# Summing the squares of a norm: additions on VectorE, or matmuls with a column of ones for every chunk

## The chip, the cores and the metric

The kernel runs on one core of one Trainium2 chip. The metric is the device time of one execution in microseconds. Each core has five engines with a queue of their own: TensorE (PE; its weight loads are listed as PEld), VectorE (DVE), ScalarE (ACT), GpSimd (POOL) and SyncE (SP), which issues most DMAs here. They meet at semaphores. Before the change three runs took 2233.70, 2236.44 and 2239.81 us; the median is 2236.44 us.

## The reference

Three transformer blocks run one after the other on 512 positions of 1024 features. The change touches the end of the third one:

```python
def rmsnorm_2(x, gain):
    xf = x.astype(jnp.float32)
    var = jnp.mean(xf * xf, axis=-1, keepdims=True)
    return (xf * lax.rsqrt(var + RMS_EPS) * gain.astype(jnp.float32)).astype(x.dtype)

def conv_ffn(h, w_up, conv_w, conv_b, w_down):
    up = h @ w_up
    ...
    gate, val = jnp.split(conv, 2, axis=-1)
    return (jax.nn.gelu(gate, approximate=True) * val) @ w_down

def second_block(...):
    h = rmsnorm_2(x, norm_mix_pre[l])
    ...
        merged = gate[:, :, 0] * y_a + gate[:, :, 1] * y_b + gate[:, :, 2] * y_c
        x = x + rmsnorm_2(merged @ w_out[l], norm_mix_post[l])
        h = rmsnorm_2(x, norm_ffn_pre[l])
        f = conv_ffn(h, ffn_w_up[l], ffn_conv_w[l], ffn_conv_b[l], ffn_w_down[l])
        x = x + rmsnorm_2(f, norm_ffn_post[l])
    return x
```

So there are three norms here: of the mixer's output (called `norm_post` in the kernel), of the input of the feed-forward (`norm_ffn2`), and of its output (`norm_last`). Each needs, for every position, the sum of squares over all 1024 features.

## The kernel before

**Layout.** Activations lie transposed: 128 features on the partitions, 512 positions along the row, eight chunks (`DC`) of 128 features. `h[:, c, :]` is chunk c. A sum over features is thus a sum over eight chunks and then over the 128 partitions.

**Products.** Each value is kept as a high and a low half; `product` (L787 to L791) makes one 128x128 by 128x512 product with three matmuls, high by high, high by low and low by high. Outputs go to four PSUM banks in turn, `stream.bank(g)`. Weights come in units through a ring of four slots (`SLOTS`). SyncE issues the DMA of a unit when the unit four places before it is freed, that is when TensorE has ended its last product of that unit; GpSimd then splits the unit into halves (`split`, L694 the high one, L696 the low one), and `split_ready` lets TensorE go on.

**A norm, before.** ScalarE squares chunk c (`square`, L1393), the first one into the buffer `SUMS[stage]` in SBUF, each other one into a PSUM bank. VectorE adds that bank to `SUMS[stage]` (`add_square`, L1864) and increments `sums_made`. After seven additions TensorE sums over the partitions (`norm_sum`, L766 to L772): four matmuls, one for each 128 positions, whose stationary operand is 128 columns of `SUMS` and whose moving operand is one column of ones. Then comes the factor: VectorE scales (L1869), ScalarE makes a first guess with Ln and Exp (L1385, L1387), VectorE refines it in three small steps (L1835, L1842, L1844), and TensorE spreads it over a row (`factor_row`, L783). ScalarE loads the activation table for Ln and Exp ahead of L1385.

**norm_post.** Eight output features of block_out are made: `together` makes the first two side by side over the input chunks as these become ready, `features` makes the other six one after the other. `post_norm` on ScalarE squares each output and copies it, scaled, to `o_post` (L1436). After the factor, VectorE multiplies it with the kept output and adds it to `h` (`post_update`, L1892 and L1899).

**norm_ffn2.** For each chunk of the new `h`, ScalarE makes the high half of the normalized input in two steps (`high`, L1400 and L1404) and then the square, and VectorE makes the low half (`low`, L1855). TensorE meanwhile multiplies each chunk with four weight units at once (`together(u, g, 4, ...)`), calls `norm_sum`, then `factor_row`. The factor is applied to the outputs, which is why these products need not wait for it. A loop over the other up-projections follows.

**norm_last.** The down-projections come in four pairs of output chunks, each made of three pieces of 8, 7 and 7 chunks of the hidden layer (`DOWN`); ScalarE squares each output as it is completed. Behind the last come `norm_sum` and `factor_row`, then sixteen VectorE operations, two for each chunk, which update `h`, and the output is stored.

## Time and profile before

| what | value |
|---|---|
| median of three runs | 2236.44 us |
| profiled execution, device time | 2237.02 us |
| its span, first to last instruction | 2235.3 us |
| TensorE busy | 2118.6 us, 95% |
| GpSimd busy | 1495.2 us, 67% |
| VectorE busy | 830.8 us, 37% |
| ScalarE busy | 491.6 us, 22% |
| share of TensorE in the chain that ended last | 88% |

The profile is of one execution. Its page gives busy times and groups of instructions; the trace behind it gives each instruction with its start and length, what the engine waited for, and TensorE's granted clock in any stretch, as a share of full speed (1.00 is 2.4 GHz, 0.50 is 1.2 GHz). The recorded length of a matmul is longer than its share of the stream, as matmuls overlap: what counts is from start to start.

### The profile page before, as it was taken

The page shows a single profiled execution, that of the slowest core. Times are in us where ns is not written, and L with a number is a line of the kernel's source. Part 1 is how long each engine was busy: PE and PEld are TensorE (multiplying, and loading weights), DVE is VectorE, ACT ScalarE, POOL GpSimd, SP SyncE. Part 2 cuts the span into 40 slices and gives each one's busy share as a digit, 9 for nine tenths or more (in the row PEclk, how much of TensorE's full clock was granted, in tenths as well). Part 3 has the DMA queues.
Part 4 walks back from the last instruction along what each step waited for, and adds up shares of the span by engine and source line. Part 5 has one row for each costly group of instructions (what it writes and reads, how often), then busy time and mean ns, then how long its engine had stood idle before and what let it go on. Part 6 is the DMA issues. An engine that isn't in the chain of part 4 may idle for free.

```text
span 2235.3 us, 25705 instructions
## 1 busy us (share of the span) xinstructions
PE 2118.6 (95%) x9829; PEld 1731.9 (77%) x9829; DVE 830.8 (37%) x1403; ACT 491.6 (22%) x954; POOL 1495.2 (67%) x797
## 2 busy tenths in 40 slices
PE   7999999999899978999999998999998988999996
PEld 5887888888787754888888887787886777888885
DVE  3342222211413777222221123665336325555302
ACT  5122111012321433211111133133111123222101
POOL 7787777788666200677777776653476874777773
PEclk9999999999999889999999999999999988999998
DMA  4222233333222000232333332211232321222332
GB/s 155 85 95 85 94 96 101 99 96 104 79 88 87 29 1 1 81 104 94 99 98 104 94 94 79 73 67 48 62 95 73 106 75 66 96 101 94 98 96 71
DMA packets 63781, 187.89 MB, mean 84 GB/s; under 512 B 6712, under 2 KB 16208, under 8 KB 63696
## 3 DMA queue, kind: packets, MB, share of 16 engines
q1 hardware_dynamic: 62496, 184.08, 25.7%
q10 hardware_dynamic: 1200, 2.63, 0.4%
q8 instruction: 58, 0.95, 0.2%
q14 instruction: 27, 0.22, 0.0%
HBM read 184.59 MB, written 2.10 MB: 84 GB/s over the span
## 4 chain that ended last, share of the span: by engine, by line
PE 88%; DVE 7%; POOL 2%; ACT 1%; issue 1%; DMA 1%; SPq 0%; DVEq 0%; ACTq 0%
PE stream_bank L789 27%; PE stream_bank L790 27%; PE stream_bank L791 27%; POOL s_ring_low L696 1%; PE work_bank L1100 1%; POOL s_ring_high L694 1%; PE work_bank L783 1%; PE work_bank L1306 1%; PE work_bank L1265 0%; PE work_bank L1041 0%; PE work_bank L1200 0%; PE work_bank L1090 0%; PE work_bank L771 0%; PE work_bank L1019 0%; PE work_bank L999 0%
## 5 line engine op out<-in xcount | busy, mean ns | idle before, releaser
L694 POOL TENSOR_TENSOR s_ring_high<-s_ring,s_zero 128x1024 fp32r<-128x1024 f32 (+2 forms) x362 | 656.6, 1814 | 674.2 <-DMA s_ring<-in_w_odd_out 168.9
L696 POOL TENSOR_TENSOR s_ring_low<-s_ring,s_ring_high 128x1024 fp32r<-128x1024 f32 (+2 forms) x362 | 829.0, 2290 | 28.4
L789 PE MATMUL stream_bank<-s_hn,s_ring_high 128*128 128x512 f32 x1672 | 658.7, 394 | 10.2 <-DVE s_hn L1855 3.8
L790 PE MATMUL stream_bank<-s_hn,s_ring_high 128*128 128x512 f32 x1672 | 654.2, 391 | 0.0
L791 PE MATMUL stream_bank<-s_hn,s_ring_low 128*128 128x512 f32 x1672 | 654.1, 391 | 0.0
L789 PEld LDWEIGHTS stream_bank<-s_hn,s_ring_high 128*128 128x128 f32 x1672 | 315.7, 189 | 78.7 <-issue 7.9
L791 PEld LDWEIGHTS stream_bank<-s_hn,s_ring_low 128*128 128x128 f32 x1672 | 315.4, 189 | 67.2
L790 PEld LDWEIGHTS stream_bank<-s_hn,s_ring_high 128*128 128x128 f32 x1672 | 315.9, 189 | 65.5
L789 PE MATMUL stream_bank<-s_act,s_ring_high 128*128 128x512 f32 x528 | 205.4, 389 | 0.0
L790 PE MATMUL stream_bank<-s_act,s_ring_high 128*128 128x512 f32 x528 | 205.4, 389 | 0.0
L791 PE MATMUL stream_bank<-s_act,s_ring_low 128*128 128x512 f32 x528 | 205.4, 389 | 0.0
L1978 DVE TENSOR_TENSOR s_tmp<-stream_bank,s_rstd_row 128x512 f32<-128x512 f32 x88 | 60.6, 691 | 294.2 <-PE stream_bank L791 282.0
L791 PEld LDWEIGHTS stream_bank<-s_act,s_ring_low 128*128 128x128 f32 x528 | 99.1, 188 | 20.7
L789 PEld LDWEIGHTS stream_bank<-s_act,s_ring_high 128*128 128x128 f32 x528 | 99.1, 188 | 20.6
L790 PEld LDWEIGHTS stream_bank<-s_act,s_ring_high 128*128 128x128 f32 x528 | 99.1, 188 | 20.4
L789 PE MATMUL stream_bank<-s_ring_high,s_hn 128*128 128x512 f32 x192 | 79.3, 413 | 30.4 <-POOL s_ring_low L696 15.2
L1400 ACT ACTIVATE work_bank<-s_h,s_cols 128x512 f32<-128x512 f32 x64 | 44.3, 692 | 288.3 <-DVE s_h L1875 265.2
L1875 DVE TENSOR_TENSOR s_h<-stream_bank,s_h 128x512 f32<-128x512 f32 x32 | 22.1, 690 | 205.7 <-PE stream_bank L791 205.7
L1864 DVE TENSOR_TENSOR s_arena<-work_bank,s_arena 128x512 f32<-128x512 f32 x56 | 38.4, 686 | 158.7 <-ACT work_bank L1393 158.7
L1501 ACT ACTIVATE s_act<-work_bank 128x512 f32 x44 | 26.4, 599 | 234.2 <-DVE work_bank L1982 234.2
L790 PE MATMUL stream_bank<-s_ring_low,s_hn 128*128 128x512 f32 x192 | 77.7, 405 | 0.0
L791 PE MATMUL stream_bank<-s_ring_high,s_hn 128*128 128x512 f32 x192 | 77.6, 404 | 0.0
(379 smaller groups left out, 2394.0 us busy)
## 6 DMA issues: line engine op xcount, KB each, us to landing
s_ring<-in_w_up SPq DMA_DIRECT2D x132, 512.0 KB, 3.5
s_ring<-in_w_down SPq DMA_DIRECT2D x24, 512.0 KB, 3.5
s_ring<-in_w_merge SPq DMA_DIRECT2D x24, 512.0 KB, 3.6
s_ring<-in_w_down SPq DMA_DIRECT2D x24, 448.0 KB, 3.3
s_ring<-in_w_ple SPq DMA_DIRECT2D x20, 512.0 KB, 3.5
s_ring<-in_w_odd SPq DMA_DIRECT2D x17, 512.0 KB, 3.5
s_ring<-in_w_even SPq DMA_DIRECT2D x16, 512.0 KB, 3.5
s_ring<-in_w_gla SPq DMA_DIRECT2D x13, 512.0 KB, 3.2
```

The lines of the kernel that those rows point to most:

```text
L694: nc.gpsimd.tensor_tensor(hi, ring[:, s, 0:n], zero[:].to_broadcast([P, n]), ALU.add).then_inc(w_high, 1)
L696: nc.gpsimd.tensor_tensor(ring_low[:, s, 0:n], ring[:, s, 0:n], hi.bitcast(F32), ALU.subtract).then_inc(split_ready[s], 1)
L783: mm = nc.tensor.matmul(work.bank(m + 1)[:, t * P:(t + 1) * P], rs_col[:, t:t + 1].to_broadcast([P, P]), ident[:], start=True, stop=True)
L789: nc.tensor.matmul(o, w(0), x(0), start=start, stop=False)
L790: nc.tensor.matmul(o, w(0), x(1), start=False, stop=False)
L791: return nc.tensor.matmul(o, w(1), x(0), start=False, stop=stop)
L1100: mm = nc.tensor.matmul(work.bank(m)[q:q + 64, j * P:T], v_m[:, j, head * 64:head * 64 + 64], pt[:, j, j * P:T], start=(j == 0), stop=True ...
L1306: mm = nc.tensor.matmul(work.bank(m)[:, c * P + 64 * e:c * P + 64 * e + 64], sprobT[:, c, e, 256 * s + b * P:256 * s + b * P + P], sv[:, i ...
L1400: steps.did(nc.scalar.activation(gained[:], h[:, c, :], ACT.Copy, scale=col(GAINS[stage], c)))
L1501: nc.scalar.activation(act[:, 0, bass.ds(2 * i + b, 1), :], work.banks[2 + b][:].unsqueeze(1), ACT.Copy).then_inc(act_high, 1)
L1864: nc.vector.tensor_tensor(SUMS[stage], work.bank(base[stage][2])[:], SUMS[stage], ALU.add).then_inc(sums_made, 1)
L1978: nc.vector.tensor_tensor(to, stream.bank(g + j)[:], rstd_row[:], ALU.mult).then_inc(stream.done[(g + j) % BANKS], 1)
```

## The change

For the three norms of the third block (`PE_SUMS`) VectorE adds nothing any more. ScalarE writes the square of every chunk to one of two buffers in SBUF, in turn. For every chunk TensorE does what it did once for each norm: four matmuls with the square as stationary operand (`norm_part`). They all add to the same four columns of a PSUM bank, so the sum over chunks is made there. The first clears the columns. `norm_part` waits for the chunk's square; all but the last increment `sums_made`, which now tells ScalarE that a buffer is free again.

Where the parts stand: in block_out, part 0 ahead of the third output and parts 1 to 6 behind the second product of outputs three to eight, part 7 at the end; in the feed-forward, part c behind the products of chunk c+1, and part 7 behind part 6; in the down-projections, parts 0 to 5 two at a time behind the first piece of the second, third and fourth pair, and parts 6 and 7 at the end.

```diff
--- before.py
+++ after.py
@@ -215,6 +215,7 @@
 GAINS = {"norm_mix0": "g_mix0", "norm_ffn0": "g_ffn0", "norm_ple0": "g_ple0", "norm_mix1": "g_mix1", "norm_ffn1": "g_ffn1",
          "norm_ple1": "g_ple1", "norm_mix2": "mix_pre", "norm_post": "mix_post", "norm_ffn2": "ffn_pre", "norm_last": "ffn_post"}
 
+PE_SUMS = ("norm_post", "norm_ffn2", "norm_last")
 BEFORE = {"norm_ffn0": "even_out", "norm_ple0": "ffn0", "norm_mix1": "ple0", "norm_ffn1": "odd_out",
           "norm_ple1": "ffn1", "norm_mix2": "ple1", "norm_post": "block_out", "norm_last": "convffn"}
 
@@ -356,8 +357,8 @@
         ple_p, at = region(A, DC, T)
         sums_ple, at = region(at, T)
         SUMS = {"norm_mix0": region(A, T)[0], "norm_ffn0": region(Y_END, T)[0], "norm_ple0": tmp[:, 2, :], "norm_mix1": sums_ple,
-                "norm_ffn1": region(Y_END, T)[0], "norm_ple1": tmp[:, 2, :], "norm_mix2": sums_ple, "norm_post": region(0, T)[0],
-                "norm_ffn2": region(A + 8 * T, T)[0], "norm_last": region(8 * T, T)[0]}
+                "norm_ffn1": region(Y_END, T)[0], "norm_ple1": tmp[:, 2, :], "norm_mix2": sums_ple, "norm_post": region(0, 2, T)[0],
+                "norm_ffn2": region(A + 8 * T, 2, T)[0], "norm_last": region(8 * T, 2, T)[0]}
 
 
         ws, at = region(Y_END, 8, P)
@@ -771,6 +772,17 @@
                     mm = nc.tensor.matmul(work.bank(m)[:, t:t + 1], SUMS[stage][:, t * P:(t + 1) * P], ones[:, 0:1], start=True, stop=True)
                 mm.then_inc(work.full[m % BANKS], 1)
 
+            def norm_part(stage, c):
+
+                m = base[stage][2]
+                if c == 0:
+                    work.wait_free(pe, m)
+                pe.wait_ge(sq_ready, DC * norm_no[stage] + c + 1)
+                for t in range(NT):
+                    mm = nc.tensor.matmul(work.bank(m)[:, t:t + 1], SUMS[stage][:, c % 2, t * P:(t + 1) * P], ones[:, 0:1],
+                                          start=(c == 0 and t == 0), stop=(c == DC - 1), skip_group_check=True)
+                mm.then_inc(*((sums_made, 1) if c < DC - 1 else (work.full[m % BANKS], 1)))
+
             def factor_row(stage):
 
                 m = base[stage][2]
@@ -800,11 +812,13 @@
             def in_order(k):
                 pass
 
-            def feature_out(u, g, x, order=range(DC), wait_x=in_order, more=0):
+            def feature_out(u, g, x, order=range(DC), wait_x=in_order, more=0, beside=None):
 
                 wait_unit(pe, u, more)
                 for i, k in enumerate(order):
                     wait_x(k)
+                    if beside and i == 2:
+                        beside()
                     mm = product(stream.bank(g)[:], weight(u, k * P), lambda p: x(k, p), i == 0, i == len(order) - 1)
                 mm.then_inc(stream.full[g % BANKS], 1)
 
@@ -813,7 +827,7 @@
                     stream.wait_free(pe, g + i)
                     feature_out(u + i, g + i, x, order)
 
-            def together(u, g, n, x, wait_x, order=range(DC)):
+            def together(u, g, n, x, wait_x, order=range(DC), beside=None):
 
                 for i in range(n):
                     stream.wait_free(pe, g + i)
@@ -825,6 +839,8 @@
                         mm = product(stream.bank(g + i)[:], weight(u + i, k * P), lambda p: x(k, p), j == 0, j == DC - 1)
                         if j == DC - 1:
                             mm.then_inc(stream.full[(g + i) % BANKS], 1)
+                    if beside and j:
+                        beside(j - 1)
 
             def token_part(u, g, i, wait_x=in_order):
 
@@ -902,8 +918,12 @@
             def ffn(stage, norm_stage, ahead):
 
                 u, g, _ = base[stage]
-                together(u, g, ahead, hn_in, hn_wait(norm_stage))
-                norm_sum(norm_stage)
+                if norm_stage == "norm_ffn2":
+                    together(u, g, ahead, hn_in, hn_wait(norm_stage), beside=lambda c: norm_part(norm_stage, c))
+                    norm_part(norm_stage, DC - 1)
+                else:
+                    together(u, g, ahead, hn_in, hn_wait(norm_stage))
+                    norm_sum(norm_stage)
                 features(u + ahead, g + ahead, max(3 - ahead, 0))
                 factor_row(norm_stage)
                 features(u + 3, g + 3, 1 if ahead < 4 else 0)
@@ -929,6 +949,9 @@
                             mm.then_inc(stream.full[n % BANKS] if part == len(DOWN) - 1 else down_half, 1)
                             u += 1
                         k0 += size
+                        if stage == "convffn" and pair_no and part == 0:
+                            for b in range(2):
+                                norm_part("norm_last", 2 * pair_no - 2 + b)
 
             def ple(stage, norm_stage, layer):
                 u, g, _ = base[stage]
@@ -1346,7 +1369,11 @@
                 u, g, _ = base["block_out"]
                 merged_in = lambda k, p: merged[:, p, k, :]
                 together(u, g, 2, merged_in, lambda k: pe.wait_ge(y_ready, 4 + k + 1))
-                features(u + 2, g + 2, 6, merged_in)
+                for i in range(2, DC):
+                    stream.wait_free(pe, g + i)
+                    if i == 2:
+                        norm_part("norm_post", 0)
+                    feature_out(u + i, g + i, merged_in, beside=lambda: norm_part("norm_post", i - 1))
 
             pe.wait_ge(consts_ready, 3)
             even_in()
@@ -1367,10 +1394,11 @@
             pool_map()
             merge(2)
             block_out()
-            norm_sum("norm_post")
+            norm_part("norm_post", DC - 1)
             factor_row("norm_post")
             ffn("convffn", "norm_ffn2", 4)
-            norm_sum("norm_last")
+            for c in range(DC - 2, DC):
+                norm_part("norm_last", c)
             factor_row("norm_last")
 
         @block.scalar
@@ -1390,7 +1418,10 @@
 
                 if c >= 2:
                     scalar.wait_ge(sums_made, (DC - 1) * norm_no[stage] + c - 1)
-                nc.scalar.activation(work.bank(base[stage][2])[:] if c else SUMS[stage], src, ACT.Square).then_inc(sq_ready, 1)
+                to = work.bank(base[stage][2])[:] if c else SUMS[stage]
+                if stage in PE_SUMS:
+                    to = SUMS[stage][:, c % 2, :]
+                nc.scalar.activation(to, src, ACT.Square).then_inc(sq_ready, 1)
 
             def high(stage, c, may_write=None):
 
@@ -2596,19 +2627,14 @@
             merge(1)
             pool_map()
             merge(2)
-            for c in range(DC):
-                add_square("norm_post", c)
             norm_scale("norm_post")
             post_update("norm_post", o_post, 0)
             for c in range(DC):
                 if c + 1 < DC:
                     post_update("norm_post", o_post, c + 1)
                 low("norm_ffn2", c)
-                add_square("norm_ffn2", c)
             norm_scale("norm_ffn2")
             convffn()
-            for c in range(DC):
-                add_square("norm_last", c)
             norm_scale("norm_last")
             for c in range(DC):
                 post_update("norm_last", o_last, c)
```

How the change moves instructions is shown at three places. The first is TensorE in block_out, third output. `s_merged` is block_out's input and `s_arena` holds the squares. Before:

```order
L789 MATMUL stream_bank1<-s_merged_59,s_ring_high 128x512 [waits split_ready2,stream_done1]
L790 MATMUL stream_bank1<-s_merged_59,s_ring_high 128x512
L791 MATMUL stream_bank1<-s_merged_59,s_ring_low_49 128x512
L789 MATMUL stream_bank1<-s_merged_59,s_ring_high 128x512
L790 MATMUL stream_bank1<-s_merged_59,s_ring_high 128x512
L791 MATMUL stream_bank1<-s_merged_59,s_ring_low_49 128x512
```

And now, where the lines of `product` are L801 to L803:

```order
L801 MATMUL stream_bank1<-s_merged_59,s_ring_high 128x512 [waits split_ready2,stream_done1]
L802 MATMUL stream_bank1<-s_merged_59,s_ring_high 128x512
L803 MATMUL stream_bank1<-s_merged_59,s_ring_low_49 128x512
L801 MATMUL stream_bank1<-s_merged_59,s_ring_high 128x512
L802 MATMUL stream_bank1<-s_merged_59,s_ring_high 128x512
L803 MATMUL stream_bank1<-s_merged_59,s_ring_low_49 128x512
L782 MATMUL work_bank1<-s_ones,s_arena 128x1 [waits sq_ready]
L782 MATMUL work_bank1<-s_ones,s_arena 128x1 x3
L801 MATMUL stream_bank1<-s_merged_59,s_ring_high 128x512
```

The four matmuls of a part now stand inside an output's products and wait for a square. The second place is TensorE at the end of the first four up-projections. Before:

```order
L789 MATMUL stream_bank0<-s_hn_50,s_ring_high 128x512 [waits hn_ready]
L790 MATMUL stream_bank0<-s_hn_50,s_ring_high 128x512
L791 MATMUL stream_bank0<-s_hn_50,s_ring_low_49 128x512
L771 MATMUL work_bank3<-s_ones,s_arena 128x1 [waits sums_made]
L771 MATMUL work_bank3<-s_ones,s_arena 128x1 x3
L783 MATMUL work_bank0<-s_ident,s_rs_col 128x128 [waits hn_ready,rstd_ready]
```

And now:

```order
L801 MATMUL stream_bank0<-s_hn_50,s_ring_high 128x512 [waits hn_ready]
L802 MATMUL stream_bank0<-s_hn_50,s_ring_high 128x512
L803 MATMUL stream_bank0<-s_hn_50,s_ring_low_49 128x512
L782 MATMUL work_bank3<-s_ones,s_arena 128x1 [waits sq_ready]
L782 MATMUL work_bank3<-s_ones,s_arena 128x1 x3
L782 MATMUL work_bank3<-s_ones,s_arena 128x1 [waits sq_ready]
L782 MATMUL work_bank3<-s_ones,s_arena 128x1 x3
L795 MATMUL work_bank0<-s_ident,s_rs_col 128x128 [waits hn_ready,rstd_ready]
```

Parts 6 and 7 stand next to each other where the one set stood. The third place is VectorE while it prepares the chunks of the feed-forward's input. Before:

```order
L1899 TENSOR_TENSOR s_h<-work_bank1,s_h 128x512 [waits dve_steps]
L1855 TENSOR_TENSOR s_hn_50<-work_bank0,s_hn_50 128x512 [waits hi_made]
L1864 TENSOR_TENSOR s_arena<-work_bank3,s_arena 128x512 [waits sums_made,sq_ready]
L1892 TENSOR_TENSOR work_bank1<-s_arena,work_bank2 128x512 [waits h_updated]
L1899 TENSOR_TENSOR s_h<-work_bank1,s_h 128x512 [waits dve_steps]
```

And now:

```order
L1930 TENSOR_TENSOR s_h<-work_bank1,s_h 128x512 [waits dve_steps]
L1886 TENSOR_TENSOR s_hn_50<-work_bank0,s_hn_50 128x512 [waits hi_made]
L1923 TENSOR_TENSOR work_bank1<-s_arena,work_bank2 128x512 [waits h_updated]
L1930 TENSOR_TENSOR s_h<-work_bank1,s_h 128x512 [waits dve_steps]
L1886 TENSOR_TENSOR s_hn_50<-work_bank0,s_hn_50 128x512 [waits hi_made]
```

The addition between the low half of one chunk and the update of the next is gone, and with it a wait for ScalarE.

## Rows read from the trace of the kernel before

**Rows 1.** Page, part 1: busy us (share of the span) xinstructions.

```profile
PE 2118.6 (95%) x9829; PEld 1731.9 (77%) x9829; DVE 830.8 (37%) x1403; ACT 491.6 (22%) x954; POOL 1495.2 (67%) x797
```

**Rows 2.** Busy time by stretch: stretch, length, each engine's busy us, clock, DMA.

```profile
1786.00:1829.40 43.40, 42.98 (x189) 35.41 (x189) 4.84 (x7) 8.41 (x15) 36.38 (x19) 1.00 0.27 93
1884.00:2080.00 196.00, 196.00 (x866) 162.38 (x865) 107.65 (x153) 50.31 (x76) 153.12 (x73) 1.00 0.29 96
2080.00:2215.00 135.00, 135.00 (x597) 111.72 (x596) 15.33 (x22) 13.54 (x22) 96.66 (x49) 1.00 0.27 86
```

**Rows 3.** Timeline of PE around two norm sums: start, length, line, tiles.

```profile
31.11 0.39 PE L791 MATMUL stream_bank<-s_ring_high,s_hn 128*128 128x512 f32 x1
...
33.83 0.39 PE L791 MATMUL stream_bank<-s_ring_high,s_hn 128*128 128x512 f32 x1
...
34.87 0.49 PE L789 MATMUL stream_bank<-s_ring_high,s_hn 128*128 128x512 f32 x1
...
37.50 0.39 PE L791 MATMUL stream_bank<-s_ring_high,s_hn 128*128 128x512 f32 x1
...
1376.76 0.39 PE L791 MATMUL stream_bank<-s_ring_high,s_hn 128*128 128x512 f32 x1
...
1380.43 0.39 PE L791 MATMUL stream_bank<-s_ring_high,s_hn 128*128 128x512 f32 x1
```

**Rows 4.** Timeline behind the last product of block_out, all engines.

```profile
1829.17 0.39 PE L791 MATMUL stream_bank<-s_merged,s_ring_low 128*128 128x512 f32 x1
...
1829.59 0.58 ACT L1393 ACTIVATE work_bank<-stream_bank 128x512 f32<-128x512 f32 x1 [4.26 <-PE stream_bank L791]
...
1830.21 0.69 DVE L1864 TENSOR_TENSOR s_arena<-work_bank,s_arena 128x512 f32<-128x512 f32 x1 [4.75 <-ACT work_bank L1393]
1830.79 1.28 ACT L1438 ACT_TABLE_LOAD   x1
...
1830.95 1.05 PE L771 MATMUL work_bank<-s_ones,s_arena 128*128 128x1 f32 x8 [1.40 <-DVE s_arena L1864]
...
1832.24 0.20 ACT L1385 ACTIVATE s_ln_ms<-s_ms 128x4 f32<-128x4 f32 x1 [0.17 <-DVE s_ms L1869]
...
1832.75 1.89 POOL L694 TENSOR_TENSOR s_ring_high<-s_ring,s_zero 128x1024 fp32r<-128x1024 f32 x1 [1.07 <-DMA s_ring<-in_w_up]
1832.91 1.75 DVE L1842 SCALAR_TENSOR_TENSOR s_rt<-s_rt,s_ms 128x4 f32<-128x4 f32 x1
```

**Rows 5.** Busy time by stretch, at the start of the up-projections.

```profile
1840.70:1846.40 5.70, 5.65 (x13) 4.45 (x14) 5.51 (x9) 4.57 (x8) 0.00 (x0) 0.50 0.00 0
```

**Rows 6.** Timeline behind the first four up-projections.

```profile
1866.98 1.89 POOL L694 TENSOR_TENSOR s_ring_high<-s_ring,s_zero 128x1024 fp32r<-128x1024 f32 x1 [29.92 <-DMA s_ring<-in_w_up]
1867.03 1.86 DVE L1835 TENSOR_TENSOR s_rt<-s_rs 128x4 f32<-128x4 f32 x1 [0.51 <-ACT s_rs L1387]
...
1869.12 2.19 DVE L1844 SCALAR_TENSOR_TENSOR s_rs_col<-s_rt,s_rs 128x4 f32<-128x4 f32 x1
```

**Rows 7.** Timeline of ACT and DVE preparing a chunk of the feed-forward's input.

```profile
1840.70 0.69 ACT L1400 ACTIVATE work_bank<-s_h,s_cols 128x512 f32<-128x512 f32 x1 [0.30 <-DVE s_hn L1855]
...
1841.42 0.60 ACT L1404 ACTIVATE s_hn<-work_bank 128x512 fp32r<-128x512 f32 x1
...
1841.91 0.60 ACT L1393 ACTIVATE work_bank<-s_h 128x512 f32<-128x512 f32 x1
1842.05 0.69 DVE L1855 TENSOR_TENSOR s_hn<-work_bank,s_hn 128x512 fp32r<-128x512 f32 x1
```

**Rows 8.** Timeline behind the last product of the kernel.

```profile
2214.91 0.39 PE L791 MATMUL stream_bank<-s_act,s_ring_low 128*128 128x512 f32 x1
...
2216.53 1.28 ACT L1438 ACT_TABLE_LOAD   x1
2216.70 0.97 PEld L771 LDWEIGHTS work_bank<-s_ones,s_arena 128*128 128x128 f32 x8 [1.82 <-DVE s_arena L1864]
...
2217.99 0.21 ACT L1385 ACTIVATE s_ln_ms<-s_ms 128x4 f32<-128x4 f32 x1 [0.17 <-DVE s_ms L1869]
```

## The prediction

> **What bounds the kernel now.** I read the page's first rows for the bound, then the stretches of the third block, then the timeline around the places where its norms stand between matmuls. TensorE is busy for 95% of the span [rows 1]. In the third block that is literal: through block_out, the up-projections and the down-projections there are three long stretches in which TensorE's busy time equals the stretch, except for 0.4 us at the start of the first [rows 2]. Two of them, 196 us and 135 us, have 100% at full granted clock. So anything that is put into TensorE's stream there adds its whole price, and anything that is taken from VectorE there gives nothing: VectorE is busy for 15.33 of 135 us in the last of them.
>
> TensorE idles in this part at three places only, where a norm must be finished: behind block_out, behind the first four up-projections, and at the end. The edit can only gain there, so each is followed link by link.
>
> **What a part costs on TensorE.** The change sums each chunk's squares by four matmuls with the squares as stationary operand and one column of ones as moving operand. Before, one such set of four closes each norm; in fp32 each matmul is two passes, so the trace shows x8. The other blocks have seven such sets in the middle of an unbroken stream, which is just what the change inserts. In the first of them [rows 3] the product before starts at 33.83, the next at 34.87 and the twelfth after it at 37.50: 3.67 us. The twelve starts up to 33.83 took 2.72 us (from 31.11). **The price of one part in the stream is 3.67 - 2.72 = 0.95 us.** The last of the seven shows the same 3.67 (1376.76 to 1380.43), and so do the five between. Only 1.04 us lies between the products on either side of the set, 0.81 us more than the usual 0.23; the rest comes from the products behind it, which start a little further apart. Where two parts stand next to each other, the second pays only its passes. Of the 0.81 us the first pass is almost free, since its weights are loaded early, and the other seven take 0.11 us each; behind another part all eight cost that, 0.89 us. I take 0.95 and 0.89; the bounds are 0 (all hidden) and 1.3 (the 1.05 us that the set took standing alone [rows 4], plus one product's slot of 0.23).
>
> Here the Trainium skill speaks against my price: its page "TensorE: Matmul & The Clock Gate", in "Seeing it yourself" and the lines ahead of it, has a floor of about 25 ns between starts of small matmuls. Eight passes would then be an estimated 0.2 us by that page, and twenty parts 4 us. The same page's section "LDWEIGHTS (loading the stationary operand)" gives the column count over 1.2 in ns, 107 ns for 128 columns, and eight of these are an estimated 0.85 us. The 0.81 us of [rows 3] agrees with the second: the weight load sets the pace.
>
> **Count and place.**
>
> 1. *block_out.* Eight parts where one set stood; the last answers to the old one, so seven are added: one ahead of the third feature, six after the second product of features 3 to 8. 7 x 0.95 = 6.65 us. The first has a wait of its own: chunk 0 ends only three matmuls before chunk 1, so TensorE comes to it 0.91 us after chunk 0's last product has started. The square ends 1.00 us after that (1829.17 to 1829.59 and 0.58, [rows 4]), and 0.05 passes to TensorE. With the lost early weight load that is 0.15 to 0.3 us; I take 0.2. Parts 1 to 6 come 1.35 us and more after the chunk is complete and wait for nothing. **+6.85 us.**
>
> 2. *The gap behind block_out.* Before: square 0.58 us (L1393), addition 0.69 us (L1864), set of matmuls at 1830.95, first step of the factor on ScalarE at 1832.24 (L1385) [rows 4]. Without the addition the matmuls start 0.73 us earlier. But ScalarE has a table load in its queue from 1830.79 to 1832.07, ahead of L1385. L1385 started 0.17 us behind it, waiting for VectorE; now the table load is the last to end, and of 0.73 us only about 0.15 are left. Even that is taken away: L1842, with both inputs in SBUF, started at 1832.91 while GpSimd's split L694 ran (1832.75 and 1.89 us), and took 1.75 us, though it handles four columns: it ended with the split. At 0.15 us earlier it starts at 1832.76, again at or behind the split, or L1844 behind it does; either way the pair ends with the split at 1834.66. The split's start hangs on the DMA issued when block_out's last unit is freed, so it shifts with TensorE. **0 us**; if the transfer lands some 0.3 us later, L1844 gets through first and 1.8 us are won, and nothing is lost at worst. The idle time before the up-projections stays, so the clock falls as before.
>
> 3. *First four up-projections.* Here too seven parts are added; the last two stand next to each other: 6 x 0.95 + 0.89 = 6.6 us. The first comes after 24 products, 8 us after the start; the low clock lasts 5.7 us [rows 5], so all run at full clock. Then comes the gap, and it absorbs one. Before, the last product of the first of the four outputs frees a unit, and GpSimd's split starts at 1866.98. L1835 of the factor starts 0.05 us later and is held for 1.86 us; L1844, at 1869.12, is held for 2.19 us by the next split and ends at 1871.31 [rows 6]. Now L1835 comes 0.9 us later relative to those splits, since the seventh part stands behind that product. It is held by the first split for 0.9 us instead of 1.86, L1842 slips in between as before, and L1844 ends with the second split as before. So 6 x 0.95 = **+5.7 us**.
>
> A new wait: ScalarE's square of chunk c needs the part of chunk c-2, since there are two buffers for squares. The part stands behind chunk c-1's twelve products, and the preparation of chunk c+1 (L1400, L1404, L1855) is queued behind that square. From the end of that part TensorE has chunk c and the next part before it wants chunk c+1: 2.72 + 0.95 = 3.67 us. The chain is 0.05 + 0.60 + 0.72 + 0.63 + 0.74 = 2.75 us [rows 7]. The 0.9 us of slack hides it, and if the chain took over 3.67 us, TensorE would wait at five chunks. The removed additions leave VectorE free, which is worth nothing, as TensorE had no wait here.
>
> 4. *Down-projections.* Three times two parts behind the first piece (eight chunks of the hidden layer) of pairs 2, 3 and 4: 3 x (0.95 + 0.89) = **+5.5 us**. Their squares are 10 us old by then, and the weights have slack: TensorE waits for none in [rows 2].
>
> 5. *The end.* Part 6 begins where TensorE fell idle and takes 0.9 us; part 7 starts at about +1.1 us behind the last product instead of 1.79 us (2214.91 to 2216.70). But the table load runs to 2217.81 and L1385 started at 2217.99 [rows 8], so again only 0.15 us comes through: **-0.15 us**. The sixteen closing operations on VectorE are unchanged.
>
> Sum: 6.85 + 0 + 5.7 + 5.5 - 0.15 = 17.9 us, on a span of 2235.3. The profiled execution took 2237.02 us (1.7 us outside the span), which makes 2254.9; against the median, 0.6 us lower, it would be 2254.3. Single runs lie 6 us apart. I forecast 2254.9 us.
>
> **Rivals.**
>
> *The parts hide* (4%). If the weight loads of the squares lay wholly under the neighbouring products, as the products' own do (0.19 us within 0.23), price 0 would leave 0.2 - 0.15 us: 2237 us, and 2241 with a few tenths each. This is the side that is not slower; it decides once a part is below 6.7 / 19 = 0.35 us. [rows 3] speaks against it seven times, and nothing in the edit differs from those sets but the accumulation.
>
> *Dearer parts or the new wait shows* (13%). At the bound of 1.3 us a part, 20 x 0.35 adds 7: 2262 us. If square and preparation took 4.5 us instead of 2.75, five waits of 0.8 us add 4: 2259 us. For it: it is a wait that was not there. Against it: the rows of its links.
>
> *The norm's critical chain gains what was meant* (2%). With both table loads out of the way and no splits in the way, 0.6 + 1.7 us behind block_out, 3.7 us (the two holds of [rows 6], less what the steps take by themselves) behind the up-projections and 0.6 us at the end would come back: 2248 us, still slower. To become faster than before it would need free parts too: 2230 us, 1%.
>
> **How the numbers follow.** Forecast 80%, between 2250 and 2258: its own unknowns are the hold by the splits (-1.8 and +1 us; L1835 missed its split by 0.05 us at one gap and escaped it by 0.03 us at the other, so before could have come out 2 us otherwise too), where the clock rises again (half a microsecond or two, three times), and 2 to 3 us of spread. Taking in part of the dearer cases, the range is 2249 to 2260. About 0.3% (6.7 us) is what a measurement of this kernel can tell from none: slower 95%, same 4%, faster 1%.
>
> **What would show it.** In the new trace: x8 rows of the new line in block_out and the down-projections, with 3.67 us over the twelve starts around each; no wait for ScalarE longer than 0.3 us before them; the four up-projections 6.6 us longer; the factor's L1385 right behind the table load at both outer gaps; the last two norm chains no more than 0.2 us shorter. I am wrong if the starts around a part are 2.9 us apart, or if TensorE waits for the normalized chunks 3 to 7.

## The result and the profile after

| | before | after |
|---|---|---|
| runs shown before the change | 2233.70, 2236.44, 2239.81 us | |
| median of the comparison | 2235.07 us (2233.2 to 2239.81, 4 runs) | 2254.64 us (2251.1 to 2254.68, 4 runs) |
| profiled execution, its span | 2237.02, 2235.3 us | 2254.66, 2252.9 us |

The ratio is 1.0079 with a 95% interval of 1.0067 to 1.0091: the kernel became slower, by 17.7 us going by the ratio. The two medians are 19.6 us apart; single runs of one kernel lie 6 us apart, and ratio and medians need not agree to a microsecond or two. Differences in us below are worked out from the ratios. The first part of the page, as in [rows 1]:

```profile
PE 2138.6 (95%) x9997; PEld 1750.7 (78%) x9997; DVE 820.4 (36%) x1382; ACT 492.1 (22%) x954; POOL 1494.6 (66%) x797
```

TensorE has 168 instructions more and 20.0 us more busy time; VectorE has 21 fewer and 10.4 us less. The stretches of [rows 2] in the kernel after (stretch, length, busy us of PE, PEld, DVE, ACT and POOL, clock, DMA share, GB/s), with the start of the up-projections [rows 5] as the second:

```profile
1788.90:1839.10 50.20, 49.95 (x245) 41.57 (x245) 0.54 (x1) 8.14 (x14) 37.25 (x19) 1.00 0.22 77
...
1848.50:1853.10 4.60, 4.60 (x11) 3.63 (x12) 4.29 (x7) 3.04 (x5) 0.00 (x0) 0.50 0.01 4
...
1900.00:2100.00 200.00, 200.00 (x884) 165.59 (x883) 108.70 (x155) 51.60 (x78) 158.53 (x74) 1.00 0.29 96
...
2115.00:2233.70 118.70, 118.70 (x549) 99.07 (x548) 0.00 (x0) 8.24 (x14) 79.54 (x41) 1.00 0.27 81
```

TensorE is still busy all the time in the three long stretches, but for 0.25 us in the first. In the last one VectorE now does nothing at all, 0.00 of 118.70 us, and that is worth nothing. Timeline of PE around the parts of block_out, the first, the second, and the product with which the spacing of twelve ends:

```profile
1799.10 0.39 PE L803 MATMUL stream_bank<-s_merged,s_ring_low 128*128 128x512 f32 x1
...
1799.65 1.02 PE L782 MATMUL work_bank<-s_ones,s_arena 128*128 128x1 f32 x8 [0.16 <-ACT s_arena L1424]
...
1808.13 0.39 PE L803 MATMUL stream_bank<-s_merged,s_ring_low 128*128 128x512 f32 x1
1808.36 0.95 PE L782 MATMUL work_bank<-s_ones,s_arena 128*128 128x1 f32 x8
1809.17 0.49 PE L801 MATMUL stream_bank<-s_merged,s_ring_high 128*128 128x512 f32 x1
...
1811.81 0.39 PE L803 MATMUL stream_bank<-s_merged,s_ring_low 128*128 128x512 f32 x1
```

Behind the second part: 1808.13 to 1811.81 is 3.68 us, less 2.72, so 0.96. Part 0 has the only wait in block_out's parts: it starts 0.55 us behind the product ahead of it, where the others start 0.23 us behind. A pair in the down-projections, on PE:

```profile
2149.14 0.39 PE L803 MATMUL stream_bank<-s_act,s_ring_low 128*128 128x512 f32 x1
2149.36 1.84 PE L782 MATMUL work_bank<-s_ones,s_arena 128*128 128x1 f32 x16
...
2153.70 0.39 PE L803 MATMUL stream_bank<-s_act,s_ring_low 128*128 128x512 f32 x1
```

4.56 us less 2.72 is 1.84 us for two parts. What PE waited for from 1788 us on (engine, line, releaser: us in total, times, longest) has no new entry but the last:

```profile
PE work_bank L795 <- DVE s_rs_col L1875: 7.9, 3, 4.2
PE stream_bank L801 <- DVE s_hn L1886: 3.8, 1, 3.8
...
PE work_bank L782 <- ACT s_arena L1424: 0.8, 2, 0.7
```

The three places where a norm must be finished. First the timeline behind block_out, to be laid beside [rows 4]:

```profile
1838.74 0.39 PE L803 MATMUL stream_bank<-s_merged,s_ring_low 128*128 128x512 f32 x1
...
1839.82 1.05 PE L782 MATMUL work_bank<-s_ones,s_arena 128*128 128x1 f32 x8 [0.69 <-ACT s_arena L1424]
...
1840.36 1.28 ACT L1469 ACT_TABLE_LOAD   x1
1841.65 0.20 ACT L1413 ACTIVATE s_ln_ms<-s_ms 128x4 f32<-128x4 f32 x1
...
1842.53 0.16 DVE L1875 SCALAR_TENSOR_TENSOR s_rs_col<-s_rt,s_rs 128x4 f32<-128x4 f32 x1
...
1842.80 1.89 POOL L695 TENSOR_TENSOR s_ring_high<-s_ring,s_zero 128x1024 fp32r<-128x1024 f32 x1 [2.57 <-DMA s_ring<-in_w_up]
```

The first step of the factor, L1413 (L1385 before), stands directly behind the table load. This time the last step of the refinement (L1875) started 0.27 us ahead of GpSimd's split and was through 0.11 us ahead of it. Then the timeline behind the first four up-projections [rows 6]:

```profile
1879.87 1.89 POOL L695 TENSOR_TENSOR s_ring_high<-s_ring,s_zero 128x1024 fp32r<-128x1024 f32 x1 [32.75 <-DMA s_ring<-in_w_up]
...
1880.79 0.99 DVE L1866 TENSOR_TENSOR s_rt<-s_rs 128x4 f32<-128x4 f32 x1 [0.51 <-ACT s_rs L1415]
...
1882.00 2.19 DVE L1875 SCALAR_TENSOR_TENSOR s_rs_col<-s_rt,s_rs 128x4 f32<-128x4 f32 x1
...
1884.25 2.08 PE L795 MATMUL work_bank<-s_ident,s_rs_col 128*128 128x128 f32 x8 [4.17 <-DVE s_rs_col L1875]
```

L1866 and L1875 are the old L1835 and L1844. And the end of the kernel [rows 8]:

```profile
2233.55 0.39 PE L803 MATMUL stream_bank<-s_act,s_ring_low 128*128 128x512 f32 x1
...
2236.47 0.20 ACT L1413 ACTIVATE s_ln_ms<-s_ms 128x4 f32<-128x4 f32 x1
...
2237.55 1.16 PE L795 MATMUL work_bank<-s_ident,s_rs_col 128*128 128x128 f32 x8 [1.87 <-DVE s_rs_col L1875]
```

Where the 17.6 us between the two spans come from, each from the starts of the same products in both traces:

| stretch | measured | forecast |
|---|---|---|
| unchanged code, up to a product at the start of block_out (1784.45 to 1786.91) | +2.5 | 0 |
| block_out, rest up to its last product (1829.17 to 1838.74) | +7.1 | +6.85 |
| gap to the factor's matmul (5.74 to 4.00) | -1.7 | 0 |
| from there to the first up-projection (5.84 to 5.75) | -0.1 | 0 |
| up-projections to the next factor's matmul (30.62 to 35.76) | +5.1 | +5.7 |
| from there to the last product (343.54 to 349.30) | +5.8 | +5.5 |
| gap at the end (4.16 to 4.00) | -0.2 | -0.15 |
| behind the last factor's matmul | -0.9 | 0 |

### The profile page after: what moved, and what is told of

It is laid out like the page before. It is cut to its first block, busy times and chain, and to the rows that moved or that the text cites. A ratio compares the mean times of both kernels' runs of the same rounds, so it can differ in the third digit from the quotient of the medians.

```text
span 2252.9 us, 26001 instructions
## 1 busy us (share of the span) xinstructions
PE 2138.6 (95%) x9997; PEld 1750.7 (78%) x9997; DVE 820.4 (36%) x1382; ACT 492.1 (22%) x954; POOL 1494.6 (66%) x797
## 4 chain that ended last, share of the span: by engine, by line
PE 88%; DVE 7%; POOL 2%; ACT 1%; issue 1%; DMA 1%; SPq 0%; DVEq 0%; ACTq 0%
PE stream_bank L801 27%; PE stream_bank L803 27%; PE stream_bank L802 27%; POOL s_ring_low L697 1%; PE work_bank L782 1%; PE work_bank L1123 1%; POOL s_ring_high L695 1%; PE work_bank L1329 1%; PE work_bank L795 1%; DVE s_arena L2346 0%; PE work_bank L1288 0%; PE work_bank L1223 0%; PE work_bank L1113 0%; DVE s_arena L2475 0%; PE work_bank L1064 0%
## 5 line engine op out<-in xcount | busy, mean ns | idle before, releaser
L801 PE MATMUL stream_bank<-s_hn,s_ring_high 128*128 128x512 f32 x1672 | 659.4, 394 | 10.2 <-DVE s_hn L1886 3.8
L803 PE MATMUL stream_bank<-s_hn,s_ring_low 128*128 128x512 f32 x1672 | 654.2, 391 | 0.0
L801 PEld LDWEIGHTS stream_bank<-s_hn,s_ring_high 128*128 128x128 f32 x1672 | 315.7, 189 | 78.4 <-issue 8.1
L803 PEld LDWEIGHTS stream_bank<-s_hn,s_ring_low 128*128 128x128 f32 x1672 | 315.5, 189 | 67.9
L801 PE MATMUL stream_bank<-s_act,s_ring_high 128*128 128x512 f32 x528 | 205.7, 390 | 0.0
L803 PE MATMUL stream_bank<-s_act,s_ring_low 128*128 128x512 f32 x528 | 205.4, 389 | 0.0
L803 PEld LDWEIGHTS stream_bank<-s_act,s_ring_low 128*128 128x128 f32 x528 | 99.1, 188 | 20.7
L801 PEld LDWEIGHTS stream_bank<-s_act,s_ring_high 128*128 128x128 f32 x528 | 99.1, 188 | 20.4
L801 PE MATMUL stream_bank<-s_ring_high,s_hn 128*128 128x512 f32 x192 | 79.3, 413 | 29.8 <-POOL s_ring_low L697 14.7
L1886 DVE TENSOR_TENSOR s_hn<-work_bank,s_hn 128x512 fp32r<-128x512 f32 x64 | 44.3, 692 | 95.9 <-ACT s_hn L1435 95.6
L803 PE MATMUL stream_bank<-s_ring_high,s_hn 128*128 128x512 f32 x192 | 77.6, 404 | 0.0
```

The source lines that it names most:

```text
L801: nc.tensor.matmul(o, w(0), x(0), start=start, stop=False)
L803: return nc.tensor.matmul(o, w(1), x(0), start=False, stop=stop)
L1886: nc.vector.tensor_tensor(hn[:, 1, c, :], work.bank(base[stage][2] + 1)[:], hn[:, 0, c, :].bitcast(F32), ALU.subtract).then_inc(hn_ready, 1)
```

## The experiments

The theory: the time is what the parts cost in TensorE's unbroken stream, about 0.95 us each, and the norm's closing chain (what runs from the last product to the factor's matmul) gives almost nothing back, because a table load or a split ends last there. The rivals: the parts hide and the new wait or the closing chain is what costs; or the additions on VectorE were worth something. The first three kernels each keep the change for one norm and have the other two as before. Code shown here is cut and in places shortened to its sense.

**The mixer's norm alone.**

```diff
-PE_SUMS = ("norm_post", "norm_ffn2", "norm_last")
+PE_SUMS = ("norm_post",)
```

The other two norms keep their additions and their one set of matmuls.

> Only norm_post is summed by parts; the other two norms keep VectorE's additions. Theory (a part costs TensorE 0.95 us in its stream, the gap behind gives back at most 1.8 us): seven parts and the first one's wait make +6.9 us at the end of block_out, and 0 to 1.8 us less from the next product on: 5.1 to 6.9 us over before. Rival (parts hide under the products' weight loads, the time of the change comes from a wait elsewhere): 0 to 1 us.

2243.19 us (2240.39 to 2246.92, 6 runs) beside 2237.17 of before (27 runs): 1.0029 [1.0016, 1.0042], some 6.5 us. The parts cost what they cost in the whole change (the stretch of block_out is 51.79 us here, 51.83 in the whole change, 44.72 before). The gap behind block_out was 5.70 us here, with the last step held by the split, and the middle gap, behind the first four up-projections, in which nothing is changed, 4.07 instead of 6.22 us. Timeline of DVE and POOL at both:

```profile
1844.25 1.89 POOL L695 TENSOR_TENSOR s_ring_high<-s_ring,s_zero 128x1024 fp32r<-128x1024 f32 x1 [2.12 <-DMA s_ring<-in_w_up]
1844.29 1.86 DVE L1871 SCALAR_TENSOR_TENSOR s_rs_col<-s_rt,s_rs 128x4 f32<-128x4 f32 x1
...
1877.03 0.16 DVE L1862 TENSOR_TENSOR s_rt<-s_rs 128x4 f32<-128x4 f32 x1 [0.51 <-ACT s_rs L1411]
1877.05 1.90 POOL L695 TENSOR_TENSOR s_ring_high<-s_ring,s_zero 128x1024 fp32r<-128x1024 f32 x1 [28.49 <-DMA s_ring<-in_w_up]
1877.23 1.74 DVE L1869 SCALAR_TENSOR_TENSOR s_rt<-s_rt,s_ms 128x4 f32<-128x4 f32 x1
```

L1871 came 0.04 us too late and was held for 1.86 us; L1862 came 0.02 us ahead of the split and took 0.16, so that only the step behind it was held by that split. Each of these two gaps has two lengths, about 2 us apart, and hundredths of a microsecond decide.

**The feed-forward's norm alone.**

```diff
-PE_SUMS = ("norm_post", "norm_ffn2", "norm_last")
+PE_SUMS = ("norm_ffn2",)
```

> Only norm_ffn2 is summed by parts. Theory: 6.6 us more for the first four up-projections, of which one part's 0.9 us is absorbed in the gap behind them by GpSimd's splits, +5.7 us in all. Rival (the new wait of ScalarE's squares for the parts starves TensorE): waits of TensorE for s_hn within the eight chunks, and more than 7 us.

2243.36 us (2241.08 to 2246.38, 10 runs): 1.0028 [1.0019, 1.0038], some 6.3 us. Parts of 0.95 us (3.67 us over the twelve starts around each), no wait of TensorE for a normalized chunk but the first, and a middle gap of 6.34 us that has the double part in it: the new wait does not show.

**The last norm alone.**

```diff
-PE_SUMS = ("norm_post", "norm_ffn2", "norm_last")
+PE_SUMS = ("norm_last",)
```

> Only norm_last is summed by parts. Theory: three pairs of parts at 1.85 us, +5.5 us at the last product, 0.15 us less behind it; +5.4 us. If the clock stays high through the factor's matmuls at the end, as in the changed kernel's profile, another 0.9 us less: +4.5 us. Rival (parts hide in the down-projections, where VectorE and ScalarE are idle): 0 to 1 us.

2240.98 us (2236.25 to 2245.24, 10 runs): 1.0018 [1.0008, 1.0028], some 4.0 us, less than the two figures expected, though both lie within the interval; the three pairs cost 1.85 us each in its profile, 5.5 in all, and the end gap was 4.00 us. The three kernels together make 0.29 + 0.28 + 0.18 = 0.75%, the whole change 0.79%: the costs add up.

**The additions gone, and no parts but the last.**

```diff
 def norm_part(stage, c):
     m = base[stage][2]
-    if c == 0:
-        work.wait_free(pe, m)
+    if c < DC - 1:
+        return
+    work.wait_free(pe, m)
...
-    start=(c == 0 and t == 0), stop=(c == DC - 1)
+    start=(t == 0), stop=(c == DC - 1)
...
 def square(stage, c, src):
-    if c >= 2:
+    if c >= 2 and stage in PE_SUMS:
+        scalar.wait_ge(sq_ready, DC * norm_no[stage] + c - 1)
+    elif c >= 2:
         scalar.wait_ge(sums_made, (DC - 1) * norm_no[stage] + c - 1)
```

> The changed kernel with parts 0 to 6 of each norm left out: the squares are written but only the last chunk's is summed, so the three factors are not the reference's. It keeps all that the change takes away (21 additions on VectorE, the one in each critical chain). Theory (removing the additions gains only about 0.15 us in each outer gap, because the table load ends last, plus up to 1.8 us where GpSimd's split holds the factor): 0 to 2 us below before. Rival (the additions cost what was taken from the chains): 2 us or more below at every run, with 0.7 us less in each gap.

2236.19 us (2233.08 to 2239.75, 10 runs): 1.0001 [0.9992, 1.0011]. All 21 additions are gone from VectorE and nothing is put in their place: the sum over the first seven chunks is left out, so the factors are not the reference's. The time stays, to within some 2 us either way. The rows say it more sharply. From the factor's matmul of the middle gap to the last product it takes 342.43 us, without the additions of the last norm; the mixer's norm alone, whose middle gap has the same length and which keeps these additions, takes 342.28. Timeline behind its last product of block_out:

```profile
1828.73 0.39 PE L804 MATMUL stream_bank<-s_merged,s_ring_low 128*128 128x512 f32 x1
...
1830.35 1.28 ACT L1472 ACT_TABLE_LOAD   x1
1831.64 0.20 ACT L1414 ACTIVATE s_ln_ms<-s_ms 128x4 f32<-128x4 f32 x1
...
1832.51 1.84 DVE L1878 SCALAR_TENSOR_TENSOR s_rs_col<-s_rt,s_rs 128x4 f32<-128x4 f32 x1
```

L1414 starts 2.91 us behind the last product where L1385 started 3.07 us behind it [rows 4]. Of the addition's 0.73 us the table load leaves 0.16, and then the split, which began at 1832.44, held L1878: the gap was 5.67 us, against 5.74 before. The middle gap was 4.07 us, as in the mixer's norm alone, where the additions remain.

**The same parts at one pass each.**

```diff
-ones[:, 0:1]
+ones_r[:]            # 128x2, rounded fp32; the squares are written as rounded fp32 too
```

> The changed kernel with the squares and the ones in the rounded fp32 format that the products use, so each of a part's matmuls is one pass instead of two (two columns of ones instead of one). Theory (the load of 128 columns of squares in each pass sets the price, 0.11 us a pass): a part falls from 0.95 to about 0.5 us, so 20 parts give back 9 us of the change's 18: +8 to +10 us over before. Rival (a part's price is a fixed cost of leaving and re-entering the stream of products): still +16 us or more.

2243.15 us (2241.98 to 2248.47, 7 runs) beside 2237.11 of before (22 runs): 1.0034 [1.0023, 1.0045], some 7.6 us, a little under the 8 to 10 expected; its middle gap had the short length, 4.07 us. Timeline of PE around a part:

```profile
1812.24 0.39 PE L805 MATMUL stream_bank<-s_merged,s_ring_low 128*128 128x512 f32 x1
1812.47 0.50 PE L784 MATMUL work_bank<-s_ones_r,s_sq_norm_post 128*128 128x2 f32 x4
...
1815.47 0.39 PE L805 MATMUL stream_bank<-s_merged,s_ring_low 128*128 128x512 f32 x1
```

3.23 us over twelve starts less 2.72 is 0.51 us, and the pairs cost 0.95. With half the passes and twice the moving columns the price halves: it goes with the number of passes and not with the moving columns or with a fixed cost of leaving the stream. Each pass loads its own 128 columns of weights (PE and PEld count the same instructions), so no run here separates a pass from its weight load. The Trainium skill, page "TensorE: Matmul & The Clock Gate", section "LDWEIGHTS (loading the stationary operand)", gives the columns over 1.2 in ns, 107 ns for 128; the 0.11 us for a pass agree with it.

**The refinement in PSUM.** The kernel before, with the mean and both intermediate columns of the factor in the norm's PSUM bank, so that no step on VectorE has two inputs in SBUF.

```diff
-tensor_tensor(rt[:, 0], rs0, rs0, mult)
-scalar_tensor_tensor(rt[:, 1], rt[:, 0], -0.5, ms, mult, mult)
-scalar_tensor_tensor(rs_col, rt[:, 1], 1.5, rs0, add, mult)
+tensor_tensor(r0, mean, rs0, mult)        # mean, r0, r1: columns 16 to 27 of the norm's bank
+scalar_tensor_tensor(r1, r0, -0.5, rs0, mult, mult)
+scalar_tensor_tensor(rs_col, r1, 1.5, rs0, add, mult)
```

> The kernel before, with the mean square and the two intermediate values of the factor's refinement kept in PSUM for the three norms of the third block, so that none of VectorE's small steps reads two operands from SBUF. Theory (those steps are held by GpSimd's splits, 1.75 us behind block_out and 1.86 + 2.19 us behind the first up-projections in the profile of before): every step takes 0.16 to 0.2 us, the middle gap is 3.7 us shorter, the first one up to 1.6 us: 3.7 to 5.3 us below before. Rival (the small steps are slow for another reason, such as VectorE's own queue): same durations, 0 us.

2232.22 us (2230.1 to 2235.29, 9 runs): 0.9979 [0.9969, 0.9989], 4.7 us faster than before. Timeline behind its first four up-projections:

```profile
1864.45 0.17 DVE L1902 TENSOR_TENSOR work_bank<-work_bank,s_rs 128x4 f32<-128x4 f32 x1 [0.48 <-ACT s_rs L1408]
1864.49 1.89 POOL L695 TENSOR_TENSOR s_ring_high<-s_ring,s_zero 128x1024 fp32r<-128x1024 f32 x1 [27.20 <-DMA s_ring<-in_w_up]
1864.66 0.17 DVE L1904 SCALAR_TENSOR_TENSOR work_bank<-work_bank,s_rs 128x4 f32<-128x4 f32 x1
1864.86 0.16 DVE L1906 SCALAR_TENSOR_TENSOR s_rs_col<-work_bank,s_rs 128x4 f32<-128x4 f32 x1
```

Two steps run inside the split's 1.89 us and take 0.17 and 0.16 us. The last of them still writes to SBUF, so it is the inputs that matter. The gap is 2.48 us instead of 6.22, and 4.15 instead of 5.74 behind block_out. So the holds of [rows 4, 6] depend on where the inputs lie. The page "SBUF — State Buffer" of the Trainium skill, section "Who interferes with whom", says that a VectorE instruction with two SBUF inputs contends with a GpSimd instruction that reads SBUF; holds with two such inputs and none with one agree with it.

**The last square apart, and the table early.** VectorE adds the first seven squares as before. TensorE sums them as soon as that is done, and the eighth square has a set of matmuls of its own, in norm_post and norm_last. The table load is put ahead of the last two squares.

```diff
+def sum_apart(stage):                # in place of norm_sum
+    for part in range(2):
+        wait for the six additions if part == 0 else for the eighth square
+        for t in range(NT):
+            matmul(work.bank(m)[:, t:t + 1], SUMS[stage][:, part, t * P:(t + 1) * P], ones[:, 0:1],
+                   start=(part == 0 and t == 0), stop=(part == 1))
...
 for c in range(DC):
+    if c == DC - 2:
+        scalar.preload_act_table_set(LNEXP)
...
-scalar.preload_act_table_set(LNEXP)
 rsqrt_guess(NT)
```

> The kernel before, with VectorE adding chunks 0 to 6 as before; in norm_post and norm_last the last square is not added but has a set of matmuls of its own behind the set for the sum, and the table load stands ahead of the last two squares. So one set is added instead of seven, in time in which TensorE is idle, and the addition and the table load leave both chains. Theory: L1385's counterpart starts 0.7 us earlier in both outer gaps (the second set begins 1.1 us behind the last product), and behind block_out that is enough to pass ahead of GpSimd's split in some executions: 1.4 to 3 us below before. Rival (the table load is not what ended last): no more than 0.3 us.

2230.33 us (2227.54 to 2234.47, 8 runs): 0.9974 [0.9963, 0.9984], 5.8 us faster, more than expected. Timeline behind the last product of block_out:

```profile
1829.67 0.39 PE L817 MATMUL stream_bank<-s_merged,s_ring_low 128*128 128x512 f32 x1
...
1832.03 0.20 ACT L1419 ACTIVATE s_ln_ms<-s_ms 128x4 f32<-128x4 f32 x1 [0.76 <-DVE s_ms L1913]
...
1832.90 0.16 DVE L1885 SCALAR_TENSOR_TENSOR s_rs_col<-s_rt,s_rs 128x4 f32<-128x4 f32 x1
...
1833.34 1.89 POOL L696 TENSOR_TENSOR s_ring_high<-s_ring,s_zero 128x1024 fp32r<-128x1024 f32 x1 [1.10 <-DMA s_ring<-in_w_up]
```

L1419 comes 2.36 us behind the last product, and the last step is through 0.3 us before the split. The gaps are 3.45, 4.07 and 3.44 us where they were 5.74, 6.22 and 4.16: 2.3, 2.15 and 0.7 us, 5.1 in all. But the middle one has no edit in it; it has the short length by luck, as in the mixer's norm alone. The other part of the difference is the clock. Before, the factor's matmul and the products behind it run partly at half speed, and here for a shorter time: 0.4 us less from the factor's matmul behind block_out to the first up-projection, 0.3 us less in the up-projections, where the low clock lasts 5.18 us behind the first product instead of 5.84, and 1.2 us less from the middle factor's matmul to the last product (342.35 instead of 343.55). With a later start of 0.5 us that makes the 6.5 us between the two spans. So at most about 3.7 us stand behind the edits, and 3.3 us behind the luck of the middle gap.

**All three**: the last square apart, the table early, the refinement in PSUM.

> The two previous kernels in one: last square apart, early table load, refinement in PSUM. Theory: 3.7 us in the middle gap, 0.7 + 1.6 us in the first, 0.7 us in the last: 5 to 7 us below before. Rival (clock and overlaps give it back): less than 3 us.

2230.66 us (2228.12 to 2234.85, 8 runs): 0.9971 [0.996, 0.9981], 6.4 us faster than before. The gaps are 3.44, 2.48 and 3.44 us. This is the fastest version by its ratio, but its interval overlaps with those of the two versions before it. Why the third edit adds so little to the pair, though the middle gap is 1.6 us shorter, the timeline of PE behind that gap shows, first with the pair and then with all three:

```profile
1869.63 0.79 PE L815 MATMUL stream_bank<-s_hn,s_ring_high 128*128 128x512 f32 x1 [1.67 <-DVE work_bank L2605]
```

```profile
1873.90 0.79 PE L815 MATMUL stream_bank<-s_hn,s_ring_high 128*128 128x512 f32 x1 [2.54 <-POOL s_ring_low L698]
```

The factor is ready so early that TensorE now waits for the split of its next weights: 3.70 us from the factor's matmul to this product instead of 2.91. The low clock lasts 5.98 us behind it instead of 4.87. Together they give back 1.3 us (343.66 instead of 342.35 us to the last product).

**Each edit of the pair alone**, one run each, to see which link ends last. First the last square apart, with the table where it was:

> The kernel with the last square apart, but the table load where it was, behind the last copy. Theory (the table load ends last once the addition is gone): from the last product of block_out and of the kernel to L1385's counterpart 2.92 us, as in the changed kernel, against 3.08 before. Rival (the second set of matmuls in the gap is what would take the time): 2.4 us.

2238.0 us, beside 2237.24 of before (6 runs). Timeline of ACT and DVE behind its last product of block_out, which starts at 1832.37:

```profile
1833.99 1.28 ACT L1478 ACT_TABLE_LOAD   x1
...
1835.28 0.20 ACT L1419 ACTIVATE s_ln_ms<-s_ms 128x4 f32<-128x4 f32 x1
...
1836.14 1.82 DVE L1884 SCALAR_TENSOR_TENSOR s_rs_col<-s_rt,s_rs 128x4 f32<-128x4 f32 x1
```

Then the table early, and the sum as before:

> The kernel before with the early table load alone; the additions all stay. Theory (before, the table load ended 0.15 us ahead of the mean square, so it was hidden): both outer gaps as before, 3.08 us from the last product to L1385's counterpart. Rival (the table load was on the chain all along): 0.7 us less.

2238.95 us. Its first step of the factor:

```profile
1834.07 0.21 ACT L1405 ACTIVATE s_ln_ms<-s_ms 128x4 f32<-128x4 f32 x1 [1.47 <-DVE s_ms L1893]
```

That is 3.07 us behind its last product (1831.00), as before. With the square apart alone the table load ends last (2.91 us); with the table early alone the addition and the matmuls behind it do (3.07); only both give 2.36 us. On one run each, only the rows bear this, not the times.

**The change, with its closing chain freed.** The changed kernel with the table early and the refinement in PSUM.

> The changed kernel with both cures of the gaps: early table load, and the refinement in PSUM. Theory: the parts in the stream still cost 6.9 + 6.6 + 5.5 = 19.0 us; against before the first gap is 2.3 us shorter, the middle one 3.7 us net of nothing (no part is absorbed now), the last 0.65 us: +12 to +13 us. Rival (with the gaps cured the change pays): not slower than before.

2248.55 us (2246.68 to 2252.72, 4 runs): 1.0048 [1.003, 1.0066], 10.7 us slower than before, where the change itself costs 17.7 (0.79%). That is a little under the 12 to 13 us expected, which lie within the interval. With every link out of the way the three gaps are about as short as with all three edits, 3.4 us each (the middle one with one part more in it than the 2.48 us there), and the parts still cost 0.95 us, the pairs 1.85. Laid beside that kernel from the starts of the same products, this one takes 6.8 us more in block_out, 6.5 in the up-projections and the middle gap, and 5.6 from there to the last product, 19 us in all: the price of the twenty parts. The whole change cost less than that because the gaps and the absorbed part gave some of it back.

## Why the prediction was right

**What bounds the kernel** held. Taking 21 additions from VectorE gave 1.0001 [0.9992, 1.0011], and the stretches in which TensorE is always busy grew by what was put in.

**The price of a part** held: 0.95 us in block_out and in the feed-forward, 0.92 for each of a pair, from a set in another block [rows 3]. The rival of dearer parts is out. So is the one of parts that hide: it needed 0.35 us, and even at one pass they cost 0.48 to 0.51 us.

**block_out** came to 7.1 us for 6.85. The step behind the difference is the wait of part 0: 0.2 us was taken, the stream around it lost 1.43 us where it loses 1.04 around the others, 0.4 us. Another 0.1 us is a wait for a split ahead of all parts, 1.69 us instead of 1.59.

**The gap behind block_out** is the step that went otherwise: 1.7 us shorter instead of unchanged. That the table load would leave only 0.15 us was right (L1413 at 2.91 us behind the last product, in all kernels with that order). That the split would hold the refinement was not: the transfer, issued 0.42 us behind the last product in both, landed at 3.99 us behind it instead of 3.51, the split began at 4.06 us behind the last product instead of 3.58 [rows 4], and the alternative named in the prediction took place. In the mixer's norm alone and in the kernel without parts it was held as forecast, so this is one throw of the two.

**The first four up-projections** gave 5.1 us for 5.7. The absorbed part is seen directly: L1866 was held for 0.99 us instead of 1.86, L1875 for 2.19 in both, and the gap stayed 6.2 us with one more part in it. The difference is the clock: behind the first product it was at 0.50 for 4.60 us (the stretch above) instead of 5.84, and 1.2 us less at half speed are 0.6 us. The low clock there lasts between 2.99 and 6.04 us in the profiles of all kernels here, so this 0.6 us can't be put down to the edit. The sign that the prediction named, 6.6 us more for these products with all seven parts, came to 6.0 for the same reason. The new wait did not show: TensorE waited for one normalized chunk only, the first, 3.8 us as before.

**The down-projections** gave 3 x 1.85 = 5.5 us as forecast. The other 0.2 us of the table's 5.8 are the clock again: it rose 9.82 us behind the factor's matmul of the middle gap (1884.25 to 1894.07) instead of 9.36 (1871.37 to 1880.73).

**The end** gave 0.16 us for 0.15, by the link named. Not forecast was another 0.9 us: the factor's matmuls took 1.16 us instead of 2.08, because the clock was still high when they ran (it fell at 2238.81, behind them).

**The sum** was right within 0.3 us, closer than its terms. The two profiled executions differ by 2.5 us ahead of every edit, and the gap behind block_out gave 1.7 us and the end 0.9 us that were not in the sum; these cancel by chance. The medians of the comparison are 19.6 us apart and the ratio makes 17.7. The experiments carry the explanation, not the hit.

## What to carry to other kernels

Moving work from an engine that has slack to the one that sets the time costs its full price, and that price can be read off the same instructions elsewhere in the trace, from start to start over some products behind them, weight loads included. An operation on the closing chain of a norm is only worth what the next link leaves of it: here a table load left 0.16 of 0.73 us, and each of two edits alone moved nothing or 0.16 us, and both together 0.7. What did pay was to look at small instructions that take ten times their usual length, and to ask who runs beside them.

## What the hardware showed that was not expected

A VectorE step on 128x4 elements takes 0.16 us, or up to 2.19 us if a GpSimd split has begun just before; with one input in PSUM it takes 0.17 us inside a running split. Since 0.02 to 0.05 us decide, a gap of the same code has two lengths, 4.1 or 6.2 us, from one kernel to the next, without any edit in it. The clock adds to it: from the factor's matmul of the middle gap to the last product, less the parts in between, it takes 342.3 to 342.4 us in the four profiles with a gap of 4.07 us, and 342.9 to 343.8 us in the six with 6.1 to 6.3 us.

Unchanged code has places with two lengths too. The product of block_out that starts at 1784.45 before and 1786.91 after lies between 1782.66 and 1789.74 in the profiles of all kernels here, 7 us, though nothing ahead of it was edited. 2.2 of the 2.5 us between before and after arise at one place of the second block. Timeline there, of DVE and PE, before:

```profile
1417.70 1.75 DVE L2365 TENSOR_SCALAR s_tot<-s_arena 128x4 f32<-128x4 f32 x2
...
1421.04 2.06 PE L1158 MATMUL work_bank<-s_arena 64*128 64x128 f32 x32 [1.80 <-DVE s_arena L2329]
```

and after:

```profile
1419.21 2.20 DVE L2396 TENSOR_SCALAR s_tot<-s_arena 128x4 f32<-128x4 f32 x2
...
1422.96 0.99 PE L1181 MATMUL work_bank<-s_arena 64*128 64x128 f32 x6 [3.99 <-DVE s_arena L2360]
```

TensorE waits there for 3.99 us instead of 1.80, and after the longer wait its clock fell to 0.50 from 1423.03 on, where it stayed at 1.00 before. Two small steps of VectorE on 128x4 elements ran 1.5 us later; whether a split held them there as in the norms was not tried. A difference of some microseconds between two single profiles says nothing about an edit until the stretch in which it arises is found.
